# A hybrid attention, pooling and expert block on eight cores: the weight stream in 97 transfers of 2 MB instead of 194 of 1 MB

## The edit

The tensor of the stream is laid out on the host in pairs of tiles, 16 KB for each partition, and the ring is twelve slots in six pairs at the same addresses. SyncE issues one transfer of 2 MB for a pair, once both tiles that were there have been used. A pair has one semaphore of arrival, on which TensorE waits for either tile. The gathers still use single slots.

```diff
-        slot = [at(f"slot{s}", [P, TILE], o + 8 * KB * s) for s in range(RING)]
+        slot_pair = [at(f"slot_pair{s}", [P, 2 * TILE], o + 16 * KB * s) for s in range(RING // 2)]
+        slot = [slot_pair[s // 2][:, s % 2 * TILE:(s % 2 + 1) * TILE] for s in range(RING)]
...
-        tile_landed = [sem(f"tile_landed{s}") for s in range(RING)]
+        pair_landed = [sem(f"pair_landed{s}") for s in range(RING // 2)]
...
-                    for n in range(a, b):
+                    for n in range(a, b, 2):
                         if n >= RING:
-                            sp.wait_ge(tile_used, n - RING + 1)
-                        sp.dma_start(slot[n % RING][:, :], stream[n]).then_inc(tile_landed[n % RING], 16)
+                            sp.wait_ge(tile_used, n - RING + 2)
+                        sp.dma_start(slot_pair[n % RING // 2][:, :], stream[n // 2])\
+                          .then_inc(pair_landed[n % RING // 2], 16)
...
-                        pe.wait_ge(tile_landed[n % RING], 16 * (n // RING + 1))
-                        w = slot[n % RING][:, :].rearrange("p (c h n) -> p c h n", c=2, h=2)
+                        pe.wait_ge(pair_landed[n % RING // 2], 16 * (n // RING + 1))
+                        w = slot[n % RING].rearrange("p (c h n) -> p c h n", c=2, h=2)
...
+    stream = np.ascontiguousarray(stream.reshape(N_TILES // 2, 2, P, TILE).transpose(0, 2, 1, 3)
+                                  .reshape(N_TILES // 2, P, 2 * TILE))
```

More of the change, by code:

```diff
@@ L416, in _ @@
                     n = FIRST["kv"] + t
-                    pe.wait_ge(tile_landed[n % RING], 16 * (n // RING + 1))
-                    w = slot[n % RING][:, :].rearrange("p (c n) -> p c n", c=C // 2)
+                    pe.wait_ge(pair_landed[n % RING // 2], 16 * (n // RING + 1))
+                    w = slot[n % RING].rearrange("p (c n) -> p c n", c=C // 2)
                     for c in range(C // 2):
```

## The computation

```python
mod = silu(c) @ w_ada + b_ada                     # 2048 x 12288: shift1, scale1, gate1, shift2, scale2, gate2
h = modulate(rms_norm(x, norm1_g), shift1, scale1)
z = h @ w_in                                      # q, k, v, pool channels, two sigmoid gates
y_attn = chunk_window_attention(q, k, v, sinks)
y_pool = per_group_linear(causal_multiscale_pool(p_in)) * pool_scale
merged = gate_attn * (y_attn @ w_branch_attn) + gate_pool * (y_pool @ w_branch_pool)
x = x + gate1 * (merged @ w_out)
h2 = modulate(rms_norm(x, norm2_g), shift2, scale2)
q = h2 @ w_query                                  # 8 heads, two halves of 128 sub-keys each
idx, gate = top_16_of_products(q, sub_keys)       # 16 of 16384 experts for each head and token
act = gelu(einsum('td,thkd->thk', h2, expert_down[idx])) * gate
x = x + gate2 * einsum('thk,thkd->td', act, expert_up[idx])
```

## The kernel as it stood

| | |
|---|---|
| time, median of 3 runs | 855.06 us (854.75 to 858.04) |
| the profiled execution, its own time | 864.25 us |
| its span on the slowest core (core 7) | 862.4 us |
| spans of the eight cores | 850.9 to 862.4 us |
| TensorE matmul busy | 595.2 us, 69% |
| VectorE busy | 219.4 us, 25% |
| weight stream | 194 transfers of 1024.0 KB, 33.8 us from issue to landing |
| all transfers | 276.52 MB, mean 321 GB/s |
| chain that ended last | DMA 76%, TensorE 17% |

### Its profile

One profiled execution on the slowest core, in us unless ns is written; L12 is line 12 of the kernel. 1 busy time (PEld: TensorE's weight loads), 2 busy tenths in 40 slices (PEclk: granted clock), 3 DMA queues, 4 the chain that ended last, 5 costly groups with the idle time before them and its releaser, 6 DMA issues.

```text
span 862.4 us, 5893 instructions; the slowest of 8 cores (850.9 to 862.4 us)
## 1 busy us (share of the span) xinstructions
PE 595.2 (69%) x2352; PEld 189.4 (22%) x2352; DVE 219.4 (25%) x393; ACT 62.2 (7%) x155; POOL 127.2 (15%) x132
## 2 busy tenths in 40 slices
PE   3866677999977666665576666667656665656877
PEld 0211142444411111111121112122111221212222
DVE  1000010020000000000100001046845766577771
ACT  0200020011000000010000001001100101001110
POOL 0000000000000000000000000002334655466621
PEclk9899998888888999999989999999678697879879
DMA  8999999999999999999999999999999999899962
GB/s 264 333 333 337 331 335 337 334 338 337 338 336 338 333 340 337 337 331 339 338 336 333 336 335 331 339 336 337 335 331 314 328 353 337 284 262 319 346 205 85
DMA packets 47419, 276.52 MB, mean 321 GB/s; under 512 B 13298, under 2 KB 13554, under 8 KB 13818
## 3 DMA queue, kind: packets, MB, share of 16 engines
q1 hardware_dynamic: 28960, 207.64, 71.8%
q0 software_dynamic: 18432, 68.51, 23.9%
HBM read 341.32 MB, written 0.52 MB: 396 GB/s over the span
## 4 chain that ended last, share of the span: by engine, by line
DMA 76%; PE 17%; issue 2%; SPq 2%; another core or an unknown queue 1%; DVE 1%; POOL 0%; ACT 0%; POOLq 0%; DVEq 0%
DMA slot<-stream 61%; DMA slot<-up,up_rows 9%; PE bank L363 8%; PE bank L624 5%; PE bank L438 4%; DMA home_last<-down,expert 3%; DMA home_mod<-down,expert 3%; SPq L298 1%; POOL slot L346 0%; DVE products_b L1001 0%; PE h_rows L473 0%; SPq L306 0%; PE h_rows L460 0%; DVE x L1012 0%
## 5 line engine op out<-in xcount | busy, mean ns | idle before, releaser
L363 PE MATMUL bank<-slot,cond_rep 128*64 128x512 f32 x768 | 203.0, 656 | 130.5 <-DMA slot<-stream 130.5
L624 PE MATMUL bank<-slot,diag 128*64 128x512 f32 x512 | 137.8, 700 | 61.0 <-DMA slot<-up,up_rows 61.0
L363 PE MATMUL bank<-slot,h_t 128*64 128x512 f32 x448 | 119.7, 676 | 30.0 <-DMA slot<-stream 28.8
L363 PEld LDWEIGHTS bank<-slot,cond_rep 128*64 128x64 f32 x768 | 50.8, 145 | 275.4 <-DMA slot<-stream 189.2
L334 POOL DMA_INDIRECT home_xr<-down,expert x6 | 6.1, 1014 | 590.2 <-DVE expert L975 588.8
L624 PEld LDWEIGHTS bank<-slot,diag 128*64 128x64 f32 x512 | 45.4, 160 | 153.2 <-issue 148.8
L346 POOL DMA_INDIRECT slot<-up,up_rows x64 | 63.2, 988 | 95.7 <-PE bank L624 48.0
L363 PEld LDWEIGHTS bank<-slot,h_t 128*64 128x64 f32 x448 | 32.3, 149 | 112.1 <-issue 64.1
L797 DVE TENSOR_TENSOR small<-h_rows,vec 128x8 f32<-128x8 f32 x8 | 1.0, 166 | 174.8 <-PE h_rows L382 174.8
L363 PE MATMUL bank<-slot,m_t 128*64 128x512 f32 x128 | 31.0, 605 | 18.7 <-DMA slot<-stream 17.9
L438 PE MATMUL bank<-slot,h_t 128*128 128x512 f32 x64 | 33.9, 701 | 0.8 <-DMA slot<-stream 0.8
(11 more groups left out here) (174 smaller groups left out, 335.8 us busy)
## 6 DMA issues: line engine op xcount, KB each, us to landing
slot<-stream SPq DMA_DIRECT2D x194, 1024.0 KB, 33.8
xr<-x_rows SPq DMA_DIRECT2D x1, 1024.0 KB, 14.6
pool_wt<-pool_w SPq DMA_DIRECT2D x1, 1024.0 KB, 32.7
keys<-keys_t SPq DMA_DIRECT2D x1, 1024.0 KB, 33.5
slot<-up,up_rows POOLq DMA_INDIRECT x64, 20.6
vec<-vec_in SPq DMA_DIRECT2D x1, 488.5 KB, 5.0
slot<-down,expert POOLq DMA_INDIRECT x22, 25.1
out<-x SPq DMA_DIRECT2D x1, 256.0 KB, 2.1
```

Source lines behind the costliest of these rows:

```text
L363: mm = pe.matmul(bank[b][h * T:(h + 1) * T, :], lhs(cc), w[:, c, h, :], start=(cc == 0 and not opened), stop=(cc == 2 * count - 1))
L624: mm = pe.matmul(bank[g][h * T:(h + 1) * T, :], diag[n // PER % DIAGS][:, n % PER, :], rows[:, h * BANK:(h + 1) * BANK], start=(n == 0), s ...
```

## On the chip

The kernel now needs 0.54% less time.

The changed kernel takes 851.62 us (median of 8 runs, 850.46 to 852.64), the kernel before 856.55 us beside it (853.40 to 859.16). The ratio is 0.9946, 95% interval 0.9930 to 0.9962: faster by 0.54%, 4.9 us by the medians. It is a small gain, and it is clear of the noise. Every ratio here compares runs of the usual, faster state alone, so it can differ by some tenths of a percent from the quotient of the medians beside it.

The account below looks back on a forecast made before the run. The prediction took the DMA transfers to bound the kernel where the change acts. It summed 855.1 + 0 (packets) + 0 (coarser ring) + 1 (late gathers) = 856 us, range 849 to 864 us.

Parts of the forecast that it names:

- No gap between packets to win back, as the busy share is already 1.00: 0 us.: In the stream: halving the packets and completions and doubling packets to 16 KB wins nothing, 0 us.
- The transfers bound the kernel; only bytes and their rate set the pace.: From 12 to 600 us: the queue is always full; the unchanged 203.4 MB take 607 us at 335 GB/s.
- The coarser ring costs nothing, 0 us.: In the stream's ring: a tile waits 3.1 us for its partner, hidden by about five queued pairs, 0 us.
- Gathers behind the stream come up to 3.1 us late: +1 us.: Behind the stream: gathers waiting for a stream slot are released up to 3.1 us late, a third charged, +1 us.
- Gathers get a third of the engines instead of half while they share them with the stream, slower.: Rival, between 600 and 657 us: gathers move 3.2 MB less, 9.5 us of transfer, giving 865 us; chance of slower 0.24.

## Looking back

### Why the prediction was wrong

I forecast no measurable change, 856 us; the kernel became 0.54% faster, 851.62 us, ratio 0.9946 (0.9930 to 0.9962). The time lies inside the range of 849 to 864 us, but the forecast was that nothing would change, and that rested on larger packets being worth 0 us.

**The main cause.** The packets of 16 KB. In the changed kernel with its paired transfers kept but each read in packets of 8 KB, the gain was gone: 868.49 us against 865.59 of the kernel before, ratio 1.0043. With packets of 16 KB the ratio was 0.9946 in the first comparison and 0.9937 in a second, so, each against the kernel before on its own chip, the packet size alone is worth about 0.9937 / 1.0043 = 0.9894, some 9 us. On one chip, with the ring in pairs in both, packets of 16 KB took 860.29 us and packets of 8 KB, one transfer for each tile, 868.24 us. Packets of 4 and 2 KB in the old ring went the other way, 1.0278 and 1.0645. A larger packet here always reads a longer run in memory as well, and no run parts the two; the paired layout alone, read in packets of 8 KB, gave nothing (1.0011).

The traces show two ways in which the larger packets act. The first is a fixed time of each packet beside that of its bytes, 7 to 9 ns: undisturbed packets (10th percentile of all) of 2, 4, 8 and 16 KB took 84, 159, 309 and 611 ns. The change takes 12416 of 24832 data packets away, 776 on each engine: 776 x 7 to 9 ns = 5.4 to 7.0 us, and 97 completions at 9 ns each are another 0.9 us. By the mean packets on one chip, 389.7 and 775.4 ns, it is only 2 x 389.7 - 775.4 = 4.0 ns, 3.1 us.

The second is the sharing of the engines once the gathers start. There the stream moves twice the bytes for each packet of the gathers, so it ends sooner and frees its ring slots for them. The means of the eight cores, in us (the first profiles are of executions of 864.25 and 851.34 us, further apart than the timed runs, and not a matched pair; experts: end of GpSimd's wait for the first experts; stream's end: start of its last packet; rest: from the first experts to the end of the span):

```
packets  kernel, chip                           experts  stream's end   rest
 8 KB    before, first profile                    587.2         656.6  269.1
16 KB    changed, first profile                   578.8         629.8  264.7
 8 KB    paired ring, transfers of 1 MB, chip 7   588.6         653.0  267.9
16 KB    changed, chip 7                          586.7         638.1  264.1
 8 KB    paired layout, old ring, chip 15         584.0         652.7  271.0
 8 KB    paired ring, transfers of 2 MB, chip 15  591.1         653.4  267.1
 4 KB    old ring, chip 15                        598.1         677.3  278.2
 2 KB    old ring, chip 15                        623.6         709.9  286.2
```

Chip 7 and chip 15 are the two chips of the later runs. In the two profiles of chip 7 the mean span shrinks by 5.7 us, 1.9 us ahead of the first experts and 3.8 us behind them. So the fixed time isn't the whole gain. How much each of the two ways gives was read from single profiles and not parted by a run.

**"No gap between packets to win back, as the busy share is already 1.00: 0 us."** This step failed: the larger packets, put at 0 us, were worth 8 to 9 us. A share of 1.00 says that the engines always have a packet in hand, not that all of that time moves bytes. The share was 1.00 at 342, 336, 328 and 315 GB/s with packets of 16, 8, 4 and 2 KB. What had to be asked was what a packet takes beside its bytes, and the trace of before held part of the answer: its completions of 4 bytes last 9 ns each. The Trainium skill, "DMA: Bandwidth & Descriptors", section "Bandwidth" ("Why small descriptors are slow (HBM only)"), tells of a fixed overhead of about 3 cycles for each packet inside the engine; at the 850 MHz that the page gives for the fabric that is an estimate of 3.5 ns, 2.7 us for 776 packets. The traces show a fixed part, of 7 to 9 ns by the undisturbed packets, and the measurement decides.

**"The transfers bound the kernel; only bytes and their rate set the pace."** The bound is right, but the rate isn't fixed: it depends on the size of the packets. TensorE doesn't set the pace: in the first profiles TensorE was busy 11 us longer and its granted clock lower in 100 to 500 us (0.86 against 0.92), yet the first experts were ready 12.6 us sooner.

**"The coarser ring costs nothing, 0 us."** Nearly right. The engines didn't run dry, share 0.99 or more from 12 to 600 us. But with packets left at 8 KB the paired kernel was 0.43% slower (1.0023 to 1.0063), so the change's other parts may give back some 3.7 us. Two transfers of 1 MB for a pair measured 1.0020, with 1.000 inside the interval. The traces point to the transfers of 2 MB in pieces of 8 KB rather than to the ring: they streamed at 333 to 334 GB/s on cores 0 to 3 in 100 to 500 us, the paired ring with transfers of 1 MB at 335 to 337. Those two ran on different chips, and which part costs it stays open; whether it also weighs on packets of 16 KB, no run shows.

**"Gathers behind the stream come up to 3.1 us late: +1 us."** Wrong in sign. From the first experts to the end core 7 takes 273.6 us before and 273.3 and 273.6 us in two profiles after, and the mean of the eight cores 269.1 us before and 264.7 and 264.1 us after. With the paired ring and packets of 8 KB it was 267.1 and 267.9 us, so the coarser release of slots isn't seen there either. With packets of 16 KB the stream also ends sooner, by 15 us on chip 7.

**"Gathers get a third of the engines instead of half while they share them with the stream, slower."** The mechanism is as forecast, the price has the wrong sign. The queues on core 7 while the first gathers are in flight (q1 the stream, q0 the gathers; packets, MB, share of 16 engines), in 595 to 605 us before, in 585 to 595 us after, and with packets of 4 KB in 605 to 615 us:

```profile
q0 software_dynamic: 231, 1.66, 52.2%
q1 hardware_dynamic: 229, 1.70, 48.0%
```

```profile
q1 hardware_dynamic: 152, 2.23, 60.9%
q0 software_dynamic: 152, 1.04, 36.1%
```

```profile
q0 software_dynamic: 373, 1.89, 54.1%
q1 hardware_dynamic: 384, 1.47, 44.8%
```

The two queues have about as many packets as each other in each window, 231 and 229, 152 and 152, 373 and 384 (completions of 4 bytes are among them), so the bytes follow the packet size: the gathers' part is 49% before, 32% after and 56% with the stream in packets of 4 KB. The Trainium skill, "DMA: Bandwidth & Descriptors", section "Queues, rings and completion order", says that an engine takes turns between its queues, a whole packet at a time, where its packet is a group of about 9 to 17 descriptors and not one record of the profile; the trace agrees that the queues take turns. What the gathers lose there the stream gains, which frees its slots sooner, and the rest of the kernel didn't grow, as the prediction had it, but shrank.

### What to carry to other kernels

A DMA share of 1.00 is not the end of the search: compare the rate at that share with what the same bytes give in larger packets. A fixed time of 7 to 9 ns is 2 to 3% of a packet of 8 KB and about 10% of one of 2 KB (9 of 84 ns), so where transfers bound the kernel, lay weights out on the host so that each partition reads one long run, and expect about what the number of packets left out times that cost gives. Where two queues share the engines, add to it that the one with the larger packets moves more of the bytes, and ask which of the two the kernel waits for. Two profiles of single executions may exaggerate a small difference; take its size from the timed ratio, and compare the same core, or all of them.

### What the runs showed that was not expected

- An undisturbed packet took 309 ns for 8 KB, the mean one 389.7 ns: most of what keeps the stream at 336 GB/s is not the fixed part but packets that took longer, with all eight cores streaming. Between 8 and 4 KB the fixed part still adds to the time almost in full, 7.9 ns by the means and 9 ns by the undisturbed ones; between 8 and 16 KB on one chip only 4.0 ns of 7 do.
- The same kernel before took 856.55 us in one comparison and 865.59 and 866.52 us on the two chips of the experiments (15 and 7), 1.1% apart, twice the effect of the change; the ratios of the change, 0.9946 and 0.9937, agree.
- Small packets also shorten the stay in the queue: 33.8 us from issue to landing with 8 KB, 23.4 and 17.8 us with 4 and 2 KB, in a slower kernel. At 336, 328 and 315 GB/s that is an estimate of eleven, seven and five transfers of 1 MB in the queue at once; what keeps the others out was not tested. The issue instructions themselves took longer, 3.0 us instead of 2.7 us in the median with 4 KB. A shorter time to landing is no sign of faster transfers.
